# Gate and up of the third expert place: standing weights, moving tokens

## The diff under test

In the third place (place 2, at most M = 170 tokens) gate and up are computed with 128 x 128 pieces of the weights standing. What moves is the tokens, already turned: first the high and low parts of 170 tokens side by side, 340 columns, under the weights' high part, and then the high part alone, 170 columns, under the weights' low part. Each of gate and up has two such pieces in a tile of 256, so four banks are in use (gate_bank, up_bank, turn_bank, misc_bank). The result is already hidden-major, so it is not turned. ScalarE copies the low halves of the banks out, VectorE adds them to the high halves, ScalarE takes silu, VectorE multiplies, and the split reads the product from SBUF. TensorE waits for the whole product of a tile before it starts the next tile's gate and up. The down products keep their form, with 42 standing columns for the second chunk in place of 128.

```diff
--- before.py
+++ after.py
@@ -60,6 +60,8 @@
 SLOT0 = [P * (place + min(place, BIG)) for place in range(E)]
 SLOTS = P * sum(CHUNKS)
 
+THIRD, M = BIG - 1, 2 * S // BIG
+
 
 STREAM = {}
 _at = 0
@@ -258,8 +260,8 @@
         VT = sb("vectors", [P, NV])
         ABT = sb("ada_bias", [P, NA])
         X = sb("residual", [P, TT, D])
-        UH = sb("u_high", [P, DC, S], F32R)
-        UL = sb("u_low", [P, DC, S], F32R)
+        U = sb("u_parts", [P, 2 * DC, S], F32R)
+        UH, UL = U[:, 0:DC, :], U[:, DC:, :]
         with ExitStack() as stage:
             YB = sb("expert_rows", [P, TT, D], into=stage)
         T = sb("scratch", [P, DC, S])
@@ -499,9 +501,16 @@
         def side(j, t):
             return t if chunks(j) == TT else j % 2
 
+        def third(j):
+            return j // TILES == THIRD
+
+
+        def takes(j):
+            return EXPERT_TILES[j % TILES][1] // P if third(j) else chunks(j)
+
         PASSES = [0]
         for j in range(NE):
-            PASSES.append(PASSES[-1] + chunks(j))
+            PASSES.append(PASSES[-1] + takes(j))
 
         def passes(j, t):
             return 2 * MOE0 + PASSES[j] + t
@@ -522,6 +531,14 @@
 
         def scores_of(h):
             return ACC[:, 1024 + 512 * (h % 2):1536 + 512 * (h % 2)]
+
+
+        BANKS = (GB, UB, SB, MB)
+        MOVING = U[:, :, :].rearrange("p (x c) s -> p x c s", x=2)
+        low_out, gate_summed = sem("low_out"), sem("gate_summed")
+
+        def sums_before(j, q):
+            return sum(takes(k) for k in range(j) if third(k)) + q
 
         block = ctx.enter_context(nc.Block())
 
@@ -1152,8 +1169,9 @@
                     hold(act, y_written[t], 16 * n)
                     if place == 0:
                         act.wait_ge(rt_mm, 1)
-                    nc.scalar.copy(YB[:, t, 0:512], ACC[:, t * D:t * D + 512])
-                    nc.scalar.copy(YB[:, t, 512:], ACC[:, t * D + 512:(t + 1) * D]).then_inc(y_ready, 1)
+                    rows = M - P if place == THIRD and t else P
+                    nc.scalar.copy(YB[0:rows, t, 0:512], ACC[0:rows, t * D:t * D + 512])
+                    nc.scalar.copy(YB[0:rows, t, 512:], ACC[0:rows, t * D + 512:(t + 1) * D]).then_inc(y_ready, 1)
                     act.wait_ge(y_ready, sum(CHUNKS[:place]) + t + 1)
                     at = SLOT0[place] + t * P
                     act.dma_start(YS[at:at + P, :], YB[:, t, :]).then_inc(y_written[t], 16)
@@ -1170,9 +1188,14 @@
             for j in range(NE):
                 w = EXPERT_TILES[j % TILES][1]
                 if j:
-                    n = chunks(j - 1) * EXPERT_TILES[(j - 1) % TILES][1]
                     act.wait_ge(ht_done, MOE0 + j)
-                    nc.scalar.copy(HH[:, 0:n], SB[:, 0:n]).then_inc(ht_hi, 1)
+                    if third(j - 1):
+                        n = takes(j - 1)
+                        act.wait_ge(w_used, down_block(b0, j - 2, NE) + 1)
+                        nc.scalar.copy(HH[:, 0:n * M].rearrange("p (q t) -> p q t", q=n), HF[:, 0:n, 0:M]).then_inc(ht_hi, 1)
+                    else:
+                        n = chunks(j - 1) * EXPERT_TILES[(j - 1) % TILES][1]
+                        nc.scalar.copy(HH[:, 0:n], SB[:, 0:n]).then_inc(ht_hi, 1)
                     place, r = turn_rounds(j - 1)
                     if place is not None:
                         rows_high(place, r)
@@ -1181,7 +1204,17 @@
                 else:
                     expert_prep(j + 1, 1 if j == 0 else 0)
                 act.wait_ge(w_used, gate_up(b0, j, 1) + 1)
-                for t in range(chunks(j)):
+                if third(j):
+
+                    act.wait_ge(ht_lo, MOE0 + j)
+                    act.wait_ge(h_done, passes(j, 0))
+                    for q in range(takes(j)):
+                        nc.scalar.copy(SG[:, q, 0:M], BANKS[2 * q][:, M:2 * M])
+                        nc.scalar.copy(HF[:, q, 0:M], BANKS[2 * q + 1][:, M:2 * M]).then_inc(low_out, 1)
+                for q in range(takes(j) if third(j) else 0):
+                    act.wait_ge(gate_summed, sums_before(j, q) + 1)
+                    nc.scalar.activation(SG[:, q, 0:M], SG[:, q, 0:M], ACT.Silu).then_inc(silu_done, 1)
+                for t in range(0 if third(j) else chunks(j)):
                     s = side(j, t)
                     act.wait_ge(h_done, passes(j, t) - 1)
                     nc.scalar.activation(SG[:, s, 0:w], (GB, UB)[s][:, 0:w], ACT.Silu).then_inc(silu_done, 1)
@@ -1791,9 +1824,31 @@
                 prep(down_block(b0, j, NE), whole(DC * EXPERT_TILES[j % TILES][1]))
 
             def tile_low(j):
+                dve.wait_ge(ht_hi, MOE0 + j + 1)
+                if third(j):
+                    n = takes(j)
+                    high, low = (h[:, 0:n * M].rearrange("p (q t) -> p q t", q=n) for h in (HH, HL))
+                    nc.vector.tensor_tensor(low, HF[:, 0:n, 0:M], high.bitcast(F32), ALU.subtract).then_inc(ht_lo, 1)
+                    dve.wait_ge(ht_lo, MOE0 + j + 1)
+                    return
                 n = chunks(j) * EXPERT_TILES[j % TILES][1]
-                dve.wait_ge(ht_hi, MOE0 + j + 1)
                 nc.vector.tensor_tensor(HL[:, 0:n], SB[:, 0:n], HH[:, 0:n].bitcast(F32), ALU.subtract).then_inc(ht_lo, 1)
+
+            def third_hidden(j):
+
+                n = takes(j)
+                for q in range(n):
+                    gate, up = (BANKS[2 * q + k] for k in range(2))
+                    dve.wait_ge(low_out, sums_before(j, q) + 1)
+                    nc.vector.tensor_tensor(SG[:, q, 0:M], gate[:, 0:M], SG[:, q, 0:M], ALU.add).then_inc(gate_summed, 1)
+                    ins = nc.vector.tensor_tensor(HF[:, q, 0:M], up[:, 0:M], HF[:, q, 0:M], ALU.add)
+                chain.link(ins)
+                for q in range(n):
+                    dve.wait_ge(silu_done, passes(j, q) + 1)
+                    ins = nc.vector.tensor_tensor(HF[:, q, 0:M], HF[:, q, 0:M], SG[:, q, 0:M], ALU.mult)
+                    ins.then_inc(h_done, 1)
+                dve.wait_ge(h_done, passes(j, n - 1) + 1)
+                dve.sem_inc(ht_done, 1)
 
             def rows_low(place, r):
                 dve.wait_ge(v_hi, ROUNDS[place] + r + 1)
@@ -1819,7 +1874,9 @@
                     expert_down_prep(j)
                 else:
                     expert_prep(j + 1, 1 if j == 0 else 0)
-                for t in range(chunks(j)):
+                if third(j):
+                    third_hidden(j)
+                for t in range(0 if third(j) else chunks(j)):
                     s = side(j, t)
                     dve.wait_ge(silu_done, passes(j, t) + 1)
                     nc.vector.tensor_tensor(HF[:, s, 0:w], (GB, UB)[s][:, w:2 * w], SG[:, s, 0:w], ALU.mult).then_inc(h_done, 1)
@@ -2455,20 +2512,51 @@
                     pe.wait_ge(y_ready, sum(CHUNKS[:place]))
                 wh, wl = parts(c, w // P, w * DC)
                 for t in range(chunks(j)):
+                    rows = M - P if third(j) and t else P
                     for k in range(w // P):
-                        at = slice(t * w + k * P, t * w + k * P + P)
+                        first = k * M + t * P if third(j) else t * w + k * P
+                        at = slice(first, first + rows)
                         for n in range(2):
                             to = slice(512 * n, 512 * n + 512)
-                            mm = product(ACC[:, t * D + 512 * n:t * D + 512 * n + 512], HH[:, at], HL[:, at],
+                            mm = product(ACC[0:rows, t * D + 512 * n:t * D + 512 * n + 512], HH[:, at], HL[:, at],
                                          wh[:, k, to], wl[:, k, to], i == 0 and k == 0, i == TILES - 1 and k == w // P - 1)
                 mm.then_inc(w_used, 1)
+
+            def third_gate_up(j, half):
+
+                i, w = j % TILES, EXPERT_TILES[j % TILES][1]
+                wh, wl = parts(gate_up(b0, j, half), 4, 8 * w)
+                for q in range(w // P):
+                    if half == 0 and q and i == 0:
+                        pe.wait_ge(ht_lo, MOE0 + j)
+                    for part in range(2):
+                        if half == 0 and q and part:
+                            pe.wait_ge(v_lo, max(ROUNDS[THIRD + 1] + min(max(i - 1, 0), 2 * CHUNKS[THIRD + 1]), 1))
+                        bank, at = BANKS[2 * q + part], slice(part * w + q * P, part * w + (q + 1) * P)
+                        for k in range(4):
+                            kk = 4 * half + k
+                            nc.tensor.matmul(bank[:, 0:2 * M].rearrange("p (x t) -> p x t", x=2), wh[:, k, at], MOVING[:, :, kk, 0:M],
+                                             start=(kk == 0), stop=False, skip_group_check=True)
+                            mm = nc.tensor.matmul(bank[:, 0:M], wl[:, k, at], UH[:, kk, 0:M], start=False, stop=(kk == DC - 1),
+                                                  skip_group_check=True)
+                return mm
 
             for j in range(NE):
                 place, i = expert(j)
```

(10 more changed lines are left out.)

## The program it belongs to

```python
def swiglu_2(h, w_gate, w_up, w_down):
    return (jax.nn.silu(h @ w_gate) * (h @ w_up)) @ w_down

def moe_swiglu(h, router_w, router_b, w_gate, w_up, w_down):
    ...
    logits = (t @ router_w).astype(jnp.float32) + router_b.astype(jnp.float32)
    top_vals, top_idx = lax.top_k(logits, TOP_K)          # TOP_K = 2
    ...
    for e in range(N_EXPERTS):                            # 8
        out = out + combine[:, e:e + 1] * swiglu_2(t, w_gate[e], w_up[e], w_down[e])
    return out.reshape(B, S, Dm)
```

## Where the time went without the edit

| what | value |
|---|---|
| median of 3 runs | 2126.99 us (2125.64 to 2127.64) |
| the profiled execution's own time | 2118.52 us |
| its span | 2116.7 us |
| granted TensorE clock, mean | 0.971 of full speed |
| TensorE products busy | 1954.0 us (92%) |
| TensorE weight loads busy | 1632.0 us (77%) |
| VectorE busy | 1360.1 us (64%) |
| ScalarE busy | 999.9 us (47%) |
| chain that ended last, by engine | PE 73%, issue 11%, DVE 9%, ACT 6% |
| HBM read | 422.31 MB |

### Its profile

How to read it: one execution, slowest core, us unless ns; L and a number is a source line. 1 busy time by engine, 2 the same in 40 slices (tenths; PEclk the granted TensorE clock), 3 DMA queues, 4 the chain that set the end, 5 groups by cost and what they waited for, 6 DMA issues and landing times.

```text
span 2116.7 us, 24841 instructions
## 1 busy us (share of the span) xinstructions
PE 1954.0 (92%) x9699; PEld 1632.0 (77%) x9699; DVE 1360.1 (64%) x1855; ACT 999.9 (47%) x1371; POOL 71.1 (3%) x95
## 2 busy tenths in 40 slices
PE   6999899989997999998988999897889999999994
PEld 5888688868886878887876878786778888877773
DVE  4766766677666747666466754657544545588885
ACT  4434533354445644335445334435444434577774
POOL 1000000000000000000000100000000000000000
PEclk9999999999999999998998999898989999999997
DMA  8777477757772247775223785331095665699994
GB/s 288 231 244 243 146 239 239 236 195 231 245 244 69 99 168 235 242 239 159 72 90 102 252 296 187 107 91 59 11 321 179 215 197 201 218 358 366 361 358 146
DMA packets 302347, 432.85 MB, mean 204 GB/s; under 512 B 11987, under 2 KB 253974, under 8 KB 301974
## 3 DMA queue, kind: packets, MB, share of 16 engines
q1 hardware_dynamic: 282208, 356.65, 51.6%
q0 software_dynamic: 17824, 67.02, 9.4%
q10 hardware_dynamic: 2198, 7.59, 0.9%
HBM read 422.31 MB, written 14.68 MB: 206 GB/s over the span
## 4 chain that ended last, share of the span: by engine, by line
PE 73%; issue 11%; DVE 9%; ACT 6%; DMA 1%; ACTq 0%; POOLq 0%; POOL 0%; DVEq 0%; SPq 0%
PE acc L1857 9%; PE acc L1859 8%; PE acc L1858 8%; PE gate_bank L1857 7%; PE gate_bank L1858 6%; PE gate_bank L1859 6%; PE up_bank L1858 6%; PE up_bank L1859 6%; PE up_bank L1857 6%; DVE w_low L1212 3%; ACT w_high L731 2%; PE turn_bank L1970 1%; DMA raw<-in_e_ffn_up 1%; ACT probs L826 1%; DVE ada_sums L1271 1%
## 5 line engine op out<-in xcount | busy, mean ns | idle before, releaser
L1212 DVE TENSOR_TENSOR w_low<-raw,w_high 128x2048 fp32r<-128x2048 f32 (+2 forms) x372 | 779.0, 2100 | 454.0 <-ACT w_high L731 453.6
L731 ACT CAST w_high<-raw 128x2048 fp32r<-128x2048 f32 (+2 forms) x372 | 651.0, 1755 | 538.4 <-PE up_bank L1859 245.3
L1857 PE MATMUL acc<-w_high,hidden_high 128*128 128x512 f32 x682 | 272.8, 400 | 16.5 <-DVE hidden_low L1796 9.4
L1859 PE MATMUL acc<-w_high,hidden_low 128*128 128x512 f32 x682 | 267.6, 392 | 0.0
L1858 PE MATMUL acc<-w_low,hidden_high 128*128 128x512 f32 x682 | 266.8, 391 | 0.0
L1857 PE MATMUL gate_bank<-w_high,u_high 128*128 128x512 f32 (+1 forms) x604 | 240.2, 398 | 17.3 <-DVE w_low L1212 6.3
L1858 PE MATMUL gate_bank<-w_low,u_high 128*128 128x512 f32 (+1 forms) x604 | 233.1, 386 | 0.0
L1859 PE MATMUL gate_bank<-w_high,u_low 128*128 128x512 f32 (+1 forms) x604 | 233.0, 386 | 0.0
L1857 PE MATMUL up_bank<-w_high,u_high 128*128 128x512 f32 (+1 forms) x588 | 226.8, 386 | 0.0
L1858 PE MATMUL up_bank<-w_low,u_high 128*128 128x512 f32 (+1 forms) x588 | 226.4, 385 | 0.0
L1859 PE MATMUL up_bank<-w_high,u_low 128*128 128x512 f32 (+1 forms) x588 | 226.4, 385 | 0.0
(11 more groups left out here) (439 smaller groups left out, 2787.8 us busy)
## 6 DMA issues: line engine op xcount, KB each, us to landing
raw<-in_o_exp_gate SPq DMA_DIRECT2D x80, 512.0 KB, 5.3
raw<-in_o_exp_up SPq DMA_DIRECT2D x80, 512.0 KB, 6.9
raw<-in_o_exp_down SPq DMA_DIRECT2D x40, 1024.0 KB, 7.8
raw_ada<-in_e_ada_w POOLq DMA_DIRECT2D x24, 1024.0 KB, 5.8
raw_ada<-in_o_ada_w POOLq DMA_DIRECT2D x24, 1024.0 KB, 5.8
raw<-in_ffn_pre_wg SPq DMA_DIRECT2D x44, 512.0 KB, 6.0
raw<-in_ffn_pre_wu SPq DMA_DIRECT2D x44, 512.0 KB, 7.1
raw<-in_ffn_pre_wd SPq DMA_DIRECT2D x22, 1024.0 KB, 4.9
```

Of the source, the lines that this page charges most:

```text
L731: ins = nc.scalar.copy(dst(WH[c % RING]), src(RAW[RAW_SLOT[c]]))
L1212: ins = nc.vector.tensor_tensor(dst(WL[c % RING]), src(RAW[RAW_SLOT[c]]), dst(WH[c % RING]).bitcast(F32), ALU.subtract)
L1857: nc.tensor.matmul(to, sh, mh, start=first, stop=False, **kw)
L1859: return nc.tensor.matmul(to, sl, mh, start=False, stop=last, **kw)
```

## On the chip

About level: a run takes 0.37% less time than it did.

The changed kernel takes 2119.39 us (median of 6 runs) beside 2127.31 us for the kernel before (6 runs): a ratio of 0.9963 with a 95% interval of 0.9949 to 0.9977, or 7.9 us less. The gain is smaller than forecast, and the time lies inside the forecast's range of 2109 to 2122 us.

What follows compares the result with a forecast made beforehand. TensorE was taken to set the pace in the third place, with transfers keeping up. Savings of 15.6 us less some 5 us of waits gave a net 11 us, for 2116 us, range 2109 to 2122 us.

Steps and rivals of the forecast that it cites:

- A pair of products of 340 and 170 columns: Third place, gate and up: 0.155 us plus 0.115 us, 0.27 us a pair; 32 pairs take 8.6 us a tile.
- A full tile saves 2.8 us and the narrow one 1.6 us: Third place: 2.4 us plus about 0.4 us of turns per full tile; 15.6 us over five full tiles and the narrow one.
- The longer drain of four banks: Third place, between tiles: copies, sums, silu and product take about 3 us, under 5.5 us of down products, except behind the narrow tile.
- misc_bank is wanted after 3.6 us and free after 5.7 us: Two third-place tiles: PE waits 2 us each for VectorE's drain; with 1 us for turn_bank, some 5 us go.
- The net is 11 us: Whole kernel: 15.6 us saved in the third place less some 5 us given back, for 2116 us.
- The strongest way to the other side: Third place: late ScalarE and VectorE stall six tiles 3.5 us each, 21 us with the 5 us, 2137 us; slower 0.08.

## Looking back

### Why the direction was right and the size too large

**The cause of the gain.** In the third place gate and up move fewer columns, and nothing is turned. In a tile without a wait gate and up take 8.60 us in place of 11.02 us, and the whole tile 14.21 us in place of 16.88 us. TensorE was never idle in the place before and the transfers moved 143 to 290 GB/s, by windows of 20 us, where they reach 365 GB/s later, so the time saved there could reach the end. It did: from the end of the place to the first copy of the last sums it is 256.9 us, where it was 257.1 us. With the two rounds that turn the next place's rows moved into the down products, where TensorE waits for neither, the place took 80.81 us in place of 93.87 us.

**The cause of the missing part.** As changed, the place took 89.45 us in one profile and 86.61 us in another. Over the 80.81 us, 4.1 us are two gaps in which TensorE waits for misc_bank. The rest goes with the granted clock at half behind them: 4.5 us in the first profile (behind both gaps), 1.7 us in the second (behind one). Moving the rounds took the gaps away, and the low clock with them: it was 1.00 throughout the place. With the two waits put 1.07 us sooner the place took 93.02 us, 6.2 us of it gaps and, by difference, 6.0 us low clock.

Step by step:

- *A pair of products of 340 and 170 columns costs 0.27 us, a tile's gate and up 8.6 us.* Right as a sum: pairs start 0.27 us apart, and tiles without a wait take 8.60 and 8.61 us. The parts were priced at 0.155 and 0.115 us, and the starts inside a pair are 0.19 and 0.08 us apart, so the rows bear out the pair and not its two parts. The short product was priced by the floor of 0.11 us at 8 columns. The Trainium skill, "TensorE: Matmul & The Clock Gate", section "LDWEIGHTS (loading the stationary operand)", puts a weight load, in nanoseconds, at its columns divided by 1.2, which by estimate is 107 ns for 128 columns; the trace agrees, with 8-column products 0.11 us apart.
- *A full tile saves 2.8 us and the narrow one 1.6 us.* Nearly: the full tile saves 2.67 us. The narrow tile saves 0.76 us (11.46 to 10.70 us), as its down products wait 0.6 us for hidden_low, which was not foreseen: VectorE does hidden_low behind a 2.29 us weight split and ends it at 1836.5 us, later than the shorter gate and up.
- *The longer drain of four banks takes about 3 us and hides behind the down products.* Right: in the first profile gate and up of the second tile end at about 1773.7 us, VectorE ends the last multiplication of silu and up at 1776.9 us, 3.2 us later, and the down products run to 1779.2 us. Behind the narrow tile, where it was expected to show, no wait is recorded either.
- *misc_bank is wanted after 3.6 us and free after 5.7 us, 2 us twice, and turn_bank costs 1 us at the first tile.* Right for misc_bank: the products behind the two waits come 2.05 and 2.04 us late. turn_bank cost 0.45 us of wait.
- *The net is 11 us, for 2116 us.* Too much by 3 us; this is the step that failed. A wait was priced as its idle time alone, at a full clock throughout. Behind such gaps the clock fell to 1.2 GHz for some 3 to 7 us in five cases of six, at 0.50 us a pair in place of 0.27. The place gained 13.1 us with the rounds moved; less 4.1 us of gaps that is 9.0 us, some 2 us under the 11 us even at a full clock (0.8 us of it in the narrow tile). Less 1.7 to 4.5 us of low clock it is 4.4 to 7.3 us in the profiles, and 7.9 us between the medians (interval 4.9 to 10.8 us). The interval of the ratio just excludes the 11 us.
- *The strongest way to the other side, a stall in each of six tiles from late drains, at 2137 us.* It did not come, but little margin was left: with the two waits lengthened by 1.07 us each, the kernel took 2125.34 us, level with before (ratio 0.9994, 0.9982 to 1.0005).

What stays open is when a gap lets the clock fall. The kernel before, with gaps of 2.65 us added to the same two tiles, kept the full clock there in both of its profiles (place 99.80 us, 5.9 us more than before, all of it in the two tiles with the gaps). But the short products are no condition: an earlier stage of one of these profiles has a gap of 2.52 us between products of 512 columns and half clock behind it. Nor does the gap alone decide: one gap of 2.05 us in an earlier stage, the same in all eight profiles, was followed by half clock in four and by the full clock in four. So whether the added gaps were spared for their products, or by something that differs from one execution to the next, is not shown. The 8.3 us that these added gaps cost in the medians, beside 5.9 us in the place, are not explained by the two profiles either; one of them is that of the fastest of nine executions, 6.6 us under their median.

### What to carry to other kernels

When a form takes more banks, look up who else uses them and in which order the draining engine reaches that drain: here the drain stood behind a 2.29 us weight split. The remedy was an order, not less work: the small borrowed use of the bank moved ahead of the long job on each engine, for 86.61 to 80.81 us in the place. And price a gap on TensorE with a possible fall of the clock behind it, here up to 3 us behind a gap of 2 us, not with its idle time alone.

### What the runs showed of the hardware

- An fp32r product with 340 columns moving and one with 170, each with its own 128 x 128 weights, start 0.27 us apart as a pair (0.19 and 0.08 us), so 510 columns in two products take 0.27 us where 512 in one product take 0.23 us, about a sixth more.
- The granted clock fell to half behind five of six gaps of 1.9 to 3.0 us among the short products, and behind none of four gaps of 2.65 us and two of 1.28 us added among products of 512 columns in the same place. In an earlier stage it did fall behind a gap of 2.52 us among products of 512 columns, each then 0.43 us from start to start in place of 0.23.
- One gap of 2.04 to 2.06 us, between the same products in eight profiles, was followed by half clock in four of them and by the full clock in the other four.
- Down products with 42 standing columns take as long as with 128: 0.23 us apart in both cases.
